# Convolution matmuls woven between the contraction steps of a projection

## The edit

The convolution is issued block by block inside `project`, behind the three matmuls of a contraction step of the second half. The steps are counted from block 2 on: step = ((m - 2) * 2 + s) * 8 + k. Group g begins at step 12 + 32 g; groups 0 to 2 get one or two blocks a step (four in three steps) over 24 steps, group 3 two blocks a step over 16 steps. The waits ahead of a group and of a piece stay, issued with the first block concerned. Mean 0 and mean 1 move from block 9 to behind unit (10, 0), and variance 0 from behind unit (10, 0) to behind unit (11, 0), ahead of mean 2. On ScalarE `pool_out(1, 0)` moves ahead of `square(0)`. Nothing is added to or taken from the computation, and the loads keep their order.

```diff
+CONV_LEAD = 12
+def conv_steps(step):
+    g, r = divmod(step - CONV_LEAD, BL)
+    if step < CONV_LEAD or g >= CG:
+        return []
+    done = lambda n: min(BL, 2 * n if g == CG - 1 else 4 * n // 3)
+    return [(g, jj) for jj in range(done(r), done(r + 1))]
...
+        pool_out(1, 0)
         square(0)
-        pool_out(1, 0)
         pool_in(1, 2, 0)
...
                 ins = nc.tensor.matmul(h_ps[n % NHB][:], l, u_hi[:, k, at], start=False, stop=(k == KD - 1))
+                if half:
+                    for g, jj in conv_steps(((m - 2) * SPH + s) * KD + k):
+                        convolve(g, jj)
             ins.then_inc(h_ready, 1)
...
-        def convolve(g):
-            pe.wait_ge(vt_done, CG * SPH + SPH * (g + 1))
-            if g:
-                pe.wait_ge(y_done, g)
-            for i in range(4 * g, 4 * g + 4):
+        def convolve(g, jj):
+            i = (g * BL + jj) // JP
+            if jj == 0:
+                pe.wait_ge(vt_done, CG * SPH + SPH * (g + 1))
+                if g:
+                    pe.wait_ge(y_done, g)
+            if jj % JP == 0:
                 pe.wait_ge(t_in[i % 2], 16 * (i // 2 + 1))
-                for j in range(JP):
-                    jj = (i % 4) * JP + j
-                    nc.tensor.matmul(cv_ps[:, jj, :], t_buf(i)[:, j, 0, :], vT[:, g, jj, 1:VW], start=True, stop=False)
-                    ins = nc.tensor.matmul(cv_ps[:, jj, :], t_buf(i)[:, j, 1, :], vT[:, g, jj, 0:NBLK], start=False, stop=True)
+            nc.tensor.matmul(cv_ps[:, jj, :], t_buf(i)[:, jj % JP, 0, :], vT[:, g, jj, 1:VW], start=True, stop=False)
+            ins = nc.tensor.matmul(cv_ps[:, jj, :], t_buf(i)[:, jj % JP, 1, :], vT[:, g, jj, 0:NBLK], start=False, stop=True)
+            if jj % JP == JP - 1:
                 ins.then_inc(t_done, 1)
...
-                    if half and m == NM - 3:
-                        mean(s)
-                if half and m % 2 == 0:
-                    convolve(m // 2 - 1)
...
             project(*last[0])
             if half:
-                variance(0)
+                mean(0)
+                mean(1)
             project(*last[1])
             if half:
+                variance(0)
                 mean(2)
```

## What the kernel has to compute

```python
u = x * (1.0 + sc1) + sh1
h = u @ w_in[l] + b_in[l]
a = h[..., :CONV_WIDTH]                       # 512 columns
gate = h[..., CONV_WIDTH:2 * CONV_WIDTH]      # 512
p = h[..., 2 * CONV_WIDTH:]                   # 512
v = a * jax.nn.sigmoid(gate)
y = lax.conv_general_dilated(                 # depthwise, 31 taps, causal
    v, conv_w[:, None, :].astype(v.dtype), window_strides=(1,),
    padding=[(CONV_KERNEL - 1, 0)], dimension_numbers=('NWC', 'WIO', 'NWC'),
    feature_group_count=CONV_WIDTH) + conv_b.astype(v.dtype)
y = _layer_norm(y, ln_g, ln_b)                # over the 512 channels
return jax.nn.silu(y)
```

## Baseline

| | |
|---|---|
| Median of 3 runs | 1869.54 us (1864.46 to 1871.54) |
| The profiled execution's own time | 1875.45 us |
| Its span | 1874.0 us |
| TensorE busy (matmuls) | 1583.0 us, 84% |
| VectorE, ScalarE, GpSimd busy | 1150.6, 798.0, 406.2 us |
| Mean granted TensorE clock | 0.916 |

### Its profile

The page is one execution under the profiler, slowest core; times in us unless marked ns, Lnnn a source line. Parts: engine busy times, 40 slices in busy tenths (PEclk is TensorE's granted clock), DMA queues, the critical chain, the costliest instruction groups (busy, mean ns, idle before and its releaser), DMA issues. The chain is left out here.

```text
span 1874.0 us, 25226 instructions
## 1 busy us (share of the span) xinstructions
PE 1583.0 (84%) x7206; PEld 1279.2 (68%) x7207; DVE 1150.6 (61%) x1404; ACT 798.0 (43%) x956; POOL 406.2 (22%) x339
## 2 busy tenths in 40 slices
PE   1999899998259788851899999999999999999563
PEld 1887688875048666641688888888888888887321
DVE  6564312123477999983547445886779665666498
ACT  2332300013434343322246445776678555565232
POOL 0001300012037556641111010110101110100295
PEclk9999888889579899965899999999999999999787
DMA  7673333311266566751549465997979776787495
GB/s 281 226 263 114 122 113 115 122 56 34 98 243 232 154 157 169 171 209 57 177 157 391 153 264 193 367 408 284 385 306 404 297 302 252 278 321 277 159 337 203
DMA packets 137533, 414.54 MB, mean 221 GB/s; under 512 B 14609, under 2 KB 39441, under 8 KB 134417
## 3 DMA queue, kind: packets, MB, share of 16 engines
q1 hardware_dynamic: 101280, 313.78, 46.6%
q0 software_dynamic: 18688, 58.77, 8.7%
q10 hardware_dynamic: 17520, 41.42, 5.7%
HBM read 338.68 MB, written 75.25 MB: 221 GB/s over the span
## 5 line engine op out<-in xcount | busy, mean ns | idle before, releaser
L1561 DVE TENSOR_TENSOR wx_lo<-stage,wx_hi 128x1024 fp32r<-128x1024 f32 x384 | 443.3, 1217 | 89.0 <-ACT wx_hi L1496 88.8
L1496 ACT ACTIVATE wx_hi<-stage 128x1024 fp32r<-128x1024 f32 x384 | 374.2, 1051 | 22.0 <-ACT yo L1510 22.0
L626 PE MATMUL h_ps<-u_hi,w_in_hi 128*128 128x512 f32 x384 | 159.3, 415 | 22.7 <-DVE u_lo L439 12.1
L1680 PE MATMUL gate_ps<-wx_hi,xe_hi 128*128 128x512 f32 x376 | 150.0, 399 | 7.1 <-DVE xe_lo L1566 4.9
L627 PE MATMUL h_ps<-u_lo,w_in_hi 128*128 128x512 f32 x384 | 154.6, 403 | 0.0
L1692 PE MATMUL y_ps<-wx_hi,h_hi 128*128 128x512 f32 x376 | 147.4, 392 | 8.3 <-DVE h_lo L1571 8.3
L628 PE MATMUL h_ps<-u_hi,w_in_lo 128*128 128x512 f32 x384 | 154.2, 401 | 0.0
L1680 PE MATMUL up_ps<-wx_hi,xe_hi 128*128 128x512 f32 x376 | 151.8, 404 | 2.5 <-DVE wx_lo L1561 2.5
L1682 PE MATMUL gate_ps<-wx_hi,xe_lo 128*128 128x512 f32 x376 | 148.2, 394 | 0.0
L1681 PE MATMUL gate_ps<-wx_lo,xe_hi 128*128 128x512 f32 x376 | 148.1, 394 | 0.0
L1682 PE MATMUL up_ps<-wx_hi,xe_lo 128*128 128x512 f32 x376 | 147.3, 392 | 0.0
(11 more groups left out here) (246 smaller groups left out, 3065.3 us busy)
## 6 DMA issues: line engine op xcount, KB each, us to landing
stage<-in_w_exp SPq DMA_DIRECT2D x384, 512.0 KB, 7.3
slots<-in_w_ada SPq DMA_DIRECT2D x48, 512.0 KB, 6.5
y_dram<-yo ACTq DMA_DIRECT2D x47, 512.0 KB, 6.6
slots<-in_conv_t SPq DMA_DIRECT2D x16, 1024.0 KB, 4.9
y_dram<-zero_i SPq DMA_DIRECT2D x8, 2048.0 KB, 15.4
w_raw<-in_w_in SPq DMA_DIRECT2D x24, 512.0 KB, 6.0
x_raw<-in_xT SPq DMA_DIRECT2D x8, 1024.0 KB, 6.6
mix_spill<-slots ACTq DMA_DIRECT2D x16, 512.0 KB, 3.4
```

Of the source, the lines that this page charges most:

```text
L626: nc.tensor.matmul(h_ps[n % NHB][:], h, u_hi[:, k, at], start=(k == 0), stop=False)
L1496: nc.scalar.activation(w_hi[:, i, :], stage[:, i, :], ACT.Copy).then_inc(hi_done[matrix], 1)
L1561: nc.vector.tensor_tensor(out=w_lo[:, i, :], in0=stage[:, i, :], in1=w_hi[:, i, :].bitcast(f32), op=ALU.subtract).then_inc(lo_done[matrix], 1)
L1680: nc.tensor.matmul(out, x_hi[:, k, :], w_hi[:, i, at], start=(k == 0), stop=False)
```

## Forecast, written ahead of the run

TensorE alone was taken to bound the stretch from 232 to 436 us; -26.9 (bursts) - 5.3 (slow projection) + 0.9 (new wait) = -31.3 us, so 1869.5 becomes 1838 us, range 1830 to 1857.

## Measured

The kernel now needs 1.5% less time.

| | before | changed |
|---|---|---|
| Median | 1870.54 us (4 runs, 1864.46 to 1872.38) | 1840.57 us (4 runs, 1839.45 to 1842.26) |
| Profiled execution, span | 1874.0 us | 1838.0 us |

The ratio is 0.9846 with a 95% interval of 0.9822 to 0.987: 30.0 us less. In a second set of runs it was 0.9844 (0.9822 to 0.9865). Forecast were 31.3 us less, 1838 us.

What follows compares the result with a forecast made beforehand.

Steps and rivals of the forecast that it cites:

- (a): Four convolution bursts: 84.09 us becomes 57.2 at full clock, 26.9 us less, including 5.7 of filter waits and 20.3 of half clock.
- (b): Projection behind the four bursts: 11.30 us of it ran at half clock; at full clock 5.3 us less.
- (c): 88 woven steps switching between projection and convolution: entering and leaving cancel, 0 per step; bounds +9.7 and -4.4 us.
- (d): First pooled product: TensorE newly waits for a difference on VectorE behind the last transposition back, +0.9 us; bounds 0 and 2.1.
- (e): Other transpositions back wait on VectorE, with weight splits and loads queued behind; all still ready in time, cost 0.
- (f): Means 0 and 1 and variance 0 moved later, pooled store moved ahead of the first square: cost 0.
- The cross-check: Sum from the other side: last block at 374.2, second pooled product at 404.3 against 436.01 us, -31.7 us.
- Bare weight loads: Rival: every switch in the weave pays at entering and leaving, +9.7 us or up to twice that, 1848 to 1858; chance 0.12.
- The swinging clock: Rival: bank changes at each woven step make the clock alternate, 0.31 of the time slow, +21.5 us, 1859.5; chance 0.06.
- the clock held down in each group: Rival: clock falls in the first woven group and stays down through each group, about 1955 us at worst; chance 0.04.

Runs made afterwards that it cites:

- the cut blocks: Changed kernel with each step's first block split behind two projection matmuls and a second block behind the third, 216 switches instead of 88: 1838.8 us, ratio 0.9821.
- the filler: Kernel before, bursts kept, with two fp32 matmuls of 512 columns on constant data ahead of each burst's wait for its third filter piece: 1852.9 us, ratio 0.9899.

## Review

### Why the prediction was right

Forecast 1838 us, measured 1840.6; -31.3 against -30.0 us, inside 1830 to 1857, and faster by more than 0.5%.

- **(a), (b) waits and half clock, -32.2 us.** Right in size. With the waits alone removed the stretch is 32.55 us shorter (205.04 - 172.49). Right also in the evidence I chose: in the four groups the clock fell only behind the wait. One sentence of it was wrong: projection had not held 1.00 everywhere. It ran at half clock behind each burst, behind the 8.87 us of wait in the first units of the second half, and for part of 149 to 165 us (0.79 above). It did no harm to the forecast: in each of these places a wait of TensorE stood ahead of the fall (0.74 us at 149 to 165 us), and the weave has none. What I had not seen is that this makes the weave itself unnecessary; I priced a cure and took it for granted that it was the one needed.
- **(c) switches, 0.** Missed by 1.2 us: from the first convolution pass to the end of the last block are 133.9 us (237.06 to 370.96), where 111 steps x 0.680 + 57.2 give 132.7. That is 0.014 us per woven step, the same as the kernel with four blocks a step shows. Leaving costs 0.08 us (0.31 - 0.227), where I had 0.06. Cutting the blocks hardly adds to it (0.3 us for 128 switches more), so the bounds of +9.7 and more, which widened the range to 1857, were far too wide.
- **(d) the new wait, +0.9.** Idle 0.74 us in the trace, and 0.95 us gone when the difference was put first.
- **(e) queues on VectorE and SyncE, 0.** Right: up to the second pooled product TensorE has no idle time but the 0.74 us of (d). The 0.8 us for ScalarE behind that product were there before.
- **(f) reordered sums, 0.** Right: 1.0005.
- **The cross-check's absolute times** (374.2 and 404.3 us) came out 3 us late: last block at 370.9, product at 401.2. That execution came to block 2 of the second half 4.5 us sooner, most of it by the clock at 149 to 165 us; the lengths fit, but for the 1.2 us of (c).
- **The rivals.** Bare weight loads: what is paid on leaving is nearly saved on entering (the cut blocks). The swinging clock and the clock held down in each group: neither, with 88 and with 216 switches the stretches are at 1.00. The last of them had a true core all the same: convolution does keep a fallen clock down, as the bursts showed and the wait in projection by contrast; it did not matter because nothing in the weave let it fall first. The rule of the Trainium skill that I weighed (page "TensorE: Matmul & The Clock Gate", section "A second HAM failure mode: psum-queue depth-cycling") describes swings from micro-idles between groups; changing banks up to 216 times did not bring them on here, where TensorE was not idle at the changes (133.90 us busy of 133.90).

### What to carry to other kernels

When the clock drops inside a run of small matmuls, look first for a short wait just ahead of the drop: here 5.7 us of waits for loads drew a stretch of half clock behind each, which cost 25 us more, and removing the waits, by two more buffers or by giving each load one more unit of work as cover, earned all of it. An elaborate interleaving did the same by the same route, and its extra steps and its later end cost 2.2 us. Price a wait in sparse work by what follows it at half clock, not by its own length, and try the simplest order that hides the load before a fine weave.

### What was unexpected of the hardware

- A wait of 1.2 to 1.6 us inside a burst of 64-column fp32 matmuls was followed by half clock every time (four of four before, four of four with the reordered sums, one of one with the filler), a wait of 2.0 us inside projection one time in three. The clock did not fall in the wait: in the first burst it fell 1.33 us after TensorE had started again, with the filler 2.2 us after.
- Once down, the clock stayed down through 11.18 us of convolution without any further wait, and rose behind 2.48 us of projection. The same convolution held 1.00 for 14.21 us where it was not down.
- Switching between fp32 matmuls with 64 columns and fp32r matmuls with 512 columns, with a change of PSUM bank each time, costs next to nothing: 0.014 us for a step with whole blocks between, and 0.3 us for the 128 more switches of the cut blocks. What is saved on entering (0.14 for 0.223 us) is paid on leaving (0.31 for 0.227 us).
- The same instructions ahead of 165 us ran with some half clock in three of the twelve profiles (before 0.79; reordered sums and four blocks a step 0.89) and with none in nine, behind the same wait of 0.74 us and 16 passes with one column each. That put the start of block 2 of the second half up to 4.5 us later (230.97 against 226.46 us); a difference of 2 us between two kernels' medians can be that.
